# State and preparation products placed between all level steps of a chunked RWKV-7 scan

## What was changed

`s_v` is cut into two parts (par = 0, 1), and the order of the parts in `iteration` on TensorE, ScalarE and VectorE is new. For a context chunk (c < 4) `s_v` and `s_old` make only the half a = 0.

```diff
+            def parts(c):
+                return 1 if isinstance(c, int) and c < NC else 2
-            def s_v(c, s, more):
+            def s_v(c, s, more, par):
+                if par == 0:
                     if more:
                         wait(pe, "a_masked", c + 1, 4, 2)
+                    else:
+                        wait(pe, "y_copied", c - 1, 2, 2)
                     pe.wait_ge(v_in[s], 16 * (c - s) + 32)
                     ready()
-                for par in range(2):
-                    for a in range(2):
+                for a in range(parts(c)):
...
             def s_old(c, s):
                 for p in range(HP):
-                    for a in range(2):
+                    for a in range(parts(c)):
...
             def iteration(c, s, state, more):      # TensorE
                 r_direct(c, s)
                 if state:
-                    s_v(c - 1, 1 - s, True)
+                    s_v(c - 1, 1 - s, True, 0)
+                r_z(c, s, 1)
+                if state:
+                    s_v(c - 1, 1 - s, True, 1)
+                r_x(c, s, 1)
+                if state:
+                    s_old(c - 1, 1 - s)
+                r_z(c, s, 2)
                 if more:
                     p_lora(c + 1, 1 - s)
-                r_z(c, s, 1)
-                if state:
-                    s_old(c - 1, 1 - s)
-                r_x(c, s, 1)
-                r_z(c, s, 2)
+                r_x(c, s, 2)
                 if state:
                     s_u(c - 1, 1 - s, True, more)
-                r_x(c, s, 2)
                 r_z(c, s, 3)
                 if state:
                     s_s(c - 1, 1 - s)
-                    s_y(c - 1, 1 - s)
                 r_x(c, s, 3)
-                r_z(c, s, 4)
                 if more:
                     p_cum(c + 1, 1 - s)
+                r_z(c, s, 4)
+                if state:
+                    s_y(c - 1, 1 - s)
+                if more:
                     p_dec(c + 1, 1 - s)
                 r_x(c, s, 4)
...
             def iteration(c, s, state, more):      # ScalarE
                 if more:
                     a_lora(c + 1, 1 - s)
-                    a_th(c + 1, 1 - s)
+                a_level(c, s, 1)
                 if state:
                     a_g(c - 1, 1 - s)
-                a_level(c, s, 1)
+                a_level(c, s, 2)
                 if state:
                     a_u(c - 1, 1 - s)
-                a_level(c, s, 2)
-                if state:
-                    a_y(c - 1, 1 - s)
+                if more:
+                    a_th(c + 1, 1 - s)
                 a_level(c, s, 3)
-                a_level(c, s, 4)
                 if more:
                     a_exp(c + 1, 1 - s)
                     a_dec(c + 1, 1 - s)
+                a_level(c, s, 4)
+                if state:
+                    a_y(c - 1, 1 - s)
                 a_level(c, s, 5)
...
             def iteration(c, s, state, more):      # VectorE
                 d_first(c, s)
-                if more:
-                    d_pre(c + 1, 1 - s)
                 d_level(c, s, 1)
                 if more:
                     d_keys(c + 1, 1 - s)
                 d_level(c, s, 2)
                 if more:
+                    d_pre(c + 1, 1 - s)
                     d_unit(c + 1, 1 - s)
-                    d_akk(c + 1, 1 - s)
                 d_level(c, s, 3)
                 if state:
                     d_state(c - 1, 1 - s)
+                if more:
+                    d_less(c + 1, 1 - s)
                 d_level(c, s, 4)
                 if more:
-                    d_less(c + 1, 1 - s)
+                    d_akk(c + 1, 1 - s)
                 d_level(c, s, 5)
```

More of the change, by code:

```diff
@@ L1011, in r_x @@
                     mm.then_inc(q["d_sum"], 1)
-            def s_v(c, s, more):
-                if more:
-                    wait(pe, "a_masked", c + 1, 4, 2)
-                pe.wait_ge(v_in[s], 16 * (c - s) + 32)
-                ready()
-                for par in range(2):
-                    for a in range(2):
[L1021 to L1025, removed]
+            def parts(c):
[3 more added lines that the diff above has]
+                    if more:
+                        wait(pe, "a_masked", c + 1, 4, 2)
+                    else:
+                        wait(pe, "y_copied", c - 1, 2, 2)
+                    pe.wait_ge(v_in[s], 16 * (c - s) + 32)
+                    ready()
+                for a in range(parts(c)):
+                    for p in range(HP):
+                        for d in range(2):
+                            mm = pe.matmul(B[par][K[d], a * W2 + p * C:a * W2 + (p + 1) * C], ak[s][K[d], par, p, a],
+                                           V[s][K[d], hd(2 * p + par)], start=(a == 0 and p == 0), stop=False, skip_group_check=True)
+                if par == 1:
+                    mm.then_inc(q["v_sum"], 1)
             def s_old(c, s):
@@ L1118, in end @@
             def end(c, s):
-                s_v(c, s, False)
+                s_v(c, s, False, 0)
+                s_v(c, s, False, 1)
                 s_old(c, s)
```

## What the kernel has to compute

```python
def _wkv_step(S, inp):
    r, w, k, v, kk, a = inp
    sk = jnp.einsum('dbhvk,dbhk->dbhv', S, kk)
    S = S * w[..., None, :] - sk[..., None] * (kk * a)[..., None, :] + v[..., None] * k[..., None, :]
    y = jnp.einsum('dbhvk,dbhk->dbhv', S, r)
    return S, y
...
    s_ctx, y_ctx = wkv_bidir(s0, *rc[:6])
    _, y_lat = wkv_bidir(s_ctx, *rl[:6])
```

## Where the time went without the edit

| | us |
|---|---|
| median of 3 runs | 3016.0 |
| profiled execution | 3026.76 |
| its span | 3025.2 |
| TensorE busy in the span | 2497.4 |
| VectorE busy | 1423.3 |
| ScalarE busy | 769.5 |
| GpSimd busy | 643.1 |
| scan, 757 to 1433 us: TensorE busy | 543.85 of 676.00 |
| scan: VectorE / ScalarE / GpSimd busy | 366.77 / 230.17 / 254.64 |

### Its profile

How to read it: one execution, slowest core, us unless ns; L and a number is a source line. 1 busy time by engine, 2 the same in 40 slices (tenths; PEclk the granted TensorE clock), 3 DMA queues, 4 the chain that set the end, 5 groups by cost and what they waited for, 6 DMA issues and landing times. The chain is left out here.

```text
span 3025.2 us, 67914 instructions
## 1 busy us (share of the span) xinstructions
PE 2497.4 (83%) x24609; PEld 1334.2 (44%) x24610; DVE 1423.3 (47%) x2182; ACT 769.5 (25%) x1463; POOL 643.1 (21%) x630
## 2 busy tenths in 40 slices
PE   7899999754777878888477762999999999998956
PEld 2344555343666766667233331333333333333322
DVE  4445322475555555554477755333333333333346
ACT  0111111101333333333223220233223323322223
POOL 1100000033433343331234422110000100010054
PEclk8899999986999999999789886999999999999978
DMA  6344211202001111110744422667994379598677
GB/s 243 110 147 147 80 63 47 98 0 77 21 24 34 36 36 32 31 32 21 265 125 127 134 70 114 255 221 272 358 408 171 135 277 384 221 346 340 234 294 289
DMA packets 129020, 477.74 MB, mean 158 GB/s; under 512 B 15960, under 2 KB 48984, under 8 KB 108826
## 3 DMA queue, kind: packets, MB, share of 16 engines
q1 hardware_dynamic: 59018, 312.11, 28.7%
q0 software_dynamic: 27696, 101.56, 9.3%
q10 hardware_dynamic: 42080, 60.89, 5.3%
HBM read 383.71 MB, written 90.80 MB: 157 GB/s over the span
## 5 line engine op out<-in xcount | busy, mean ns | idle before, releaser
L2154 PE MATMUL ex_S<-ex_wgu,ex_xT 128*64 x1280 | 567.6, 596 | 8.3 <-DVE ex_wgu L2338 7.3
L336 PE MATMUL prj_acc<-early_hT,prj_w 128*128 128x512 f32 (+1 forms) x1024 | 411.4, 561 | 10.0 <-DVE early_hT L448 10.0
L2154 PEld LDWEIGHTS ex_S<-ex_wgu,ex_xT 128*64 128x64 f32 x1280 | 175.5, 138 | 373.1 <-issue 373.1
L2176 PE MATMUL ex_O<-ex_wd,ex_hidT 128*64 x640 | 300.2, 613 | 27.6 <-ACT ex_hidT L2214 21.7
L2178 PE MATMUL ex_O<-ex_wd,ex_hidT 128*64 128x512 f32 x640 | 300.6, 614 | 0.0
L2226 ACT COPY ex_wd<-ex_wd 128x2048 f32 x80 | 152.0, 1900 | 530.1 <-issue 450.3
L336 PEld LDWEIGHTS prj_acc<-early_hT,prj_w 128*128 128x128 f32 x1024 | 193.2, 191 | 211.7 <-issue 195.7
L2156 PE MATMUL ex_S<-ex_wgu,ex_xT 128*64 128x512 f32 x640 | 286.4, 601 | 0.0
L2156 PE MATMUL ex_S<-route_wgu,ex_xT 128*64 128x512 f32 x640 | 281.2, 592 | 0.0
L2355 DVE COPY ex_y<-ex_O 128x512 f32<-128x512 f32 x160 | 110.6, 692 | 248.1 <-PE ex_O L2178 248.1
L2116 POOL COPY ex_idx_now<-ex_idx 128x1 int32 (+1 forms) x81 | 15.8, 195 | 814.0 <-PE ex_T L2142 806.4
(11 more groups left out here) (403 smaller groups left out, 4554.4 us busy)
## 6 DMA issues: line engine op xcount, KB each, us to landing
ex_wgu<-in_w_e_gu SPq DMA_DIRECT2D x63, 2048.0 KB, 8.4
ex_wd<-in_w_e_down SPq DMA_DIRECT2D x63, 1024.0 KB, 9.5
eslots<-ex_y ACTq DMA_DIRECT2D x80, 512.0 KB, 7.7
prj_wa<-in_w_ada POOLq DMA_DIRECT2D x16, 1024.0 KB, 5.0
eslots<-mg_zf SPq DMA_DIRECT2D x32, 512.0 KB, 8.3
prj_w<-in_w_in SPq DMA_DIRECT2D x27, 512.0 KB, 3.2
sc_rk<-u SPq DMA_DIRECT2D x80, 128.0 KB, 2.9
mod_w<-in_w_ada SPq DMA_DIRECT2D x4, 2048.0 KB, 13.9
```

The lines of the kernel that those rows point to most:

```text
L336: mm = pe.matmul(acc[s][:, b:b + tn], w[s][:, k, :], hT[:, k, t0:t0 + tn], start=(k == 0), stop=(k == KD - 1))
L2154: pe.matmul(S[s][0:C, :], xT[s][:, k, 0:C], wgu[:, bass.ds(n % GU, 1), k, :].rearrange("p o f -> p (o f)"), start=(k == 0), stop=(k == KD ...
L2176: pe.matmul(bank[0:C, :], hidT[:, k, 0:C], wd[:, bass.ds(n % DN, 1), k, at].rearrange("p o d -> p (o d)"), start=(k == 0), stop=(k == 1))
```

## Forecast, written ahead of the run

The prediction took TensorE as close to being the bound in the scan, leaving only its idle time to gain: 38 us there plus about 7 us from the context chunks, 3016 - 45 = 2971 us, range 2940 to 3003.

## Measured

Run time stayed within half a per cent, down by 0.39%.

Over 20 runs each on one chip, the kernel before took 3026.98 us and the changed kernel 3013.62 us in the median. The ratio is 0.9961, with a 95% interval of 0.9945 to 0.9976: a gain of about 13 us (0.4%), where 45 us were forecast. That lies among the outcomes within half a per cent, which had been given a chance of 0.15.

What follows compares the result with a forecast made beforehand.

Steps and rivals of the forecast that it cites:

- The first level shrinks by nearly 3 us: First level stretch of a scan chunk, 4.68 us: half the value product and the low-rank product move later, nearly 3 us less.
- The second and third levels grow by 1.5 us each: Second and third level stretches, 3.20 and 4.25 us, take the work moved from the first: about 1.5 us more each.
- The fourth and fifth levels gain: Stretches of 5.87 and 4.74 us shorten as state sum and output product separate and ScalarE's exponentials come earlier; no size given.
- The stretch behind the last level stays: Operand building, transposes and masks after the fifth level, 9.16 us, hold none of the moved work and should not change.
- Of 3.24 us of idle TensorE per chunk, 2 us can be recovered, since the rest is issue: TensorE's idle time in the five level stretches of a scan chunk: 2 us recoverable over 19 chunks, 38 us.
- The context halves are worth 7 us: Four context chunks drop half of the value and old-state products, 2.4 and 1.2 us per chunk: about 7 us.
- A moved product waits for its input and holds up the levels: In TensorE's order, a product before its input is ready delays the next level: 1.5 us net per chunk, 3040 us; slower 0.08.

## Review

### Why the forecast of 45 us was wrong

The kernel became 13 us faster (3026.98 to 3013.62 us, ratio 0.9961, interval 0.9945 to 0.9976), not 45. The direction was right, but partly by luck: the steady latent chunks, where most of the gain was forecast, did not get faster. The size was wrong, and the range of 2940 to 3003 us missed.

**Main cause: TensorE's own instruction stream.** In the scan TensorE executes about 1750 instructions per chunk, most of them 64x64 products and their weight loads, and the trace shows them fetched in blocks of 16384 bytes. In the changed kernel 34 of its 35 gaps of 1.3 to 3.5 us end 2.0 to 3.0 us after such a fetch began, where about 7 would by chance. The new order removed waits for other engines: idle time ended by ScalarE's copies in the products of the levels fell from 30.3 to 9.9 us over the scan. TensorE then ran into the end of its instructions instead: idle time in front of these products that no other engine ended ("issue") rose from 30.7 to 64.4 us. A test kernel had the value product of the latent chunks written as 5 wide products in place of 32 narrow ones, which mixes the heads and gives up the layer's result but leaves 108 instructions fewer per chunk at the same busy time of TensorE (528.5 against 528.7 us). There those 64.4 us became 20.0 us, and the scan was 42.5 us shorter than in the changed kernel, in one execution of each. With that edit in both orders the new one was 57.2 us ahead (3069.16 against 3011.92 us); with the narrow products it is 13 us ahead. The edit is worth much in the new order only: in the old one the scan did not get shorter (686.3 against 674.8 us).

The steps of the forecast, one by one; the stretches are means over the latent chunks 7 to 18 of 20, of one execution of each kernel:

- *The first level shrinks by nearly 3 us.* Right, and by more: 5.35 to 1.58 us.
- *The second and third levels grow by 1.5 us each.* The third grew by 1.0 us, the second by 2.9 us. With the five wide products the second grew by only 1.3 us, so the excess over the forecast went with the instructions.
- *The fourth and fifth levels gain.* Wrong as built: 6.00 to 6.52 and 4.75 to 5.18 us. With the five wide products they do gain, to 5.68 and 4.66 us.
- *The stretch behind the last level stays.* Right: 10.90 and 10.64 us.
- *Of 3.24 us of idle TensorE per chunk, 2 us can be recovered, since the rest is issue.* This is the step that failed. It counted the waits for issue as a fixed remainder, read from the old order, and here they grew as the other waits shrank. Per whole chunk, waits for other engines fell from 3.38 to 1.93 us, but idle time that only issue ended rose from 3.02 to 5.93 us, and the chunk went from 34.63 to 35.50 us, where 2 us less were forecast. With the new order alone, all context halves put back, it took 34.74 us. With the five wide products issue was back at 3.12 us and the chunk at 32.61 us, 2.0 us under the kernel before.
- *The context halves are worth 7 us.* Left out alone, in the old order, they gave a ratio of 0.9977 (0.9956 to 0.9998), about 7 us. On top of the new order they gave nothing that could be measured: the order alone had 0.9964 (0.9948 to 0.9981), both 0.9961.
- *A moved product waits for its input and holds up the levels* was the named way to lose. In the new order the state product waited for ScalarE's copy of its input `us` in every chunk, 6.2 us over 19 chunks or 0.3 us each, and the cumulative sum shows no wait; this is a small part of the loss.

What was gained came from the start of the scan. In the profiled executions chunk 0 took 31.12 us before and 26.74 us after, and chunks 1 to 5 took 34.95 us each before and 31.37 us after (31.71 us with the order alone), 22.3 us less together; chunks 7 to 18 gave 10.4 us of it back. In chunks 1 to 5 it was mostly busy time of TensorE that fell, from 139.9 to 127.5 us, and less the idle time, from 34.8 to 29.4 us. Why the old order was slower there is open. The granted clock was 0.95 in chunks 3, 4 and 5 of the kernel before and 1.00 in the same chunks with the change, with the order alone and with the halves alone left out. In each of the three it stood at the lower of its two levels for 3.4 us; two of the falls came 0.7 and 1.1 us behind idle gaps of 2.6 and 2.1 us, the third behind no such gap. An estimate from these figures, 0.05 x 35 us x 3, puts 5 us at most on the clock. The same code also stands in other places of the 16384-byte blocks there, and no run moved the code alone to test it. That the old order did not get faster with the five wide products is not explained in full either: its chunks 7 to 18 had as much idle time for issue as without them (3.02 us) and 0.9 us more of busy time.

### What to carry to other kernels

Where an engine executes many tiny instructions, as TensorE does here with about 1750 per chunk, its idle time marked as issue is not a constant to subtract: closing other waits can turn into more of it. Before filling gaps with more small products, count the instructions per stretch against the fetches in the trace, and look whether gaps fall inside groups of like products. Fewer and wider instructions can be worth more there than a better order, as the 42.5 us of the scan show, and an edit of the computation should be judged on its own stretch when later stages depend on the data.

### What was not expected of the hardware

A jump back in a loop cost TensorE more here than a fetch in line: 4.54 us of idle time at the one below, where the gaps counted above are 1.3 to 3.5 us. The scan's loop makes two chunks in each of five passes, and around each of the four jumps back one chunk is slower, 38.77 to 38.98 us against 32.44 to 33.14 us for the one behind it. Two chunks of the kernel before, and the time after the jump (length, then busy time and instructions of TensorE's matmuls, its weight loads, VectorE, ScalarE and GpSimd, then TensorE's granted clock, DMA share and GB/s):

```profile
1075.74:1114.64 38.90, 29.79 (x880) 25.47 (x878) 19.00 (x36) 12.03 (x32) 13.45 (x11) 0.91 0.11 31
1114.64:1147.78 33.14, 27.47 (x871) 22.97 (x868) 18.78 (x36) 11.68 (x31) 13.49 (x11) 1.00 0.13 35
1094.30:1101.20 6.90, 5.57 (x121) 5.60 (x123) 1.51 (x4) 0.00 (x0) 4.17 (x4) 0.51 0.02 5
```

TensorE's timeline at the jump:

```profile
1090.01 1.08 PE L969 MATMUL sc_B<-sc_arT,sc_kT 64*64 64x128 f32 x32
1095.63 0.48 PE L981 MATMUL sc_R<-sc_eye,sc_abi 64*64 64x64 f32 x4 [4.54 <-issue]
```

TensorE stood idle for 4.54 us with nothing but issue in its way; in that idle time, at 1094.30 us, the granted clock fell, and it was 0.51 up to 1101.20 us, the lower level of 1.2 GHz; the chunk took 38.90 us where the next took 33.14 us. The Trainium skill, on its page Runtime: NRT & Kernel Launch, section Instruction fetch mechanics, says that a taken branch breaks the sequential fetching of instructions, and that a target outside the two pages held makes the engine wait for a transfer. The gap of 4.54 us at the jump agrees with that, and two packets of 16384 bytes start in it, at 1091.03 and 1092.59 us.
